# A hybrid decoder step on one core: the mixers' pieces in a new order on every engine, dt in another bank

### What is the reference?

```python
proj = rmsnorm(x, g_mix_pre) @ w_in            # -> z, xBC, dt, q, k, v
xbc  = silu(causal_conv(xBC, width 4))         # x (8 heads x 64), B and C (2 groups x 128)
dt   = softplus(dt + dt_bias)
# per chunk of 128 rows: y_diag = (C B^T * decay) (x dt); y_off = C state * decay; state = decay state + B^T (x dt)
y_ssd = group_rmsnorm((y_diag + y_off + d_skip x) * silu(z))
y_att = sliding-window attention over this and the previous 128 rows, with a sink per head
mem_k, mem_v = rmsnorm(mem) @ w_xk, rmsnorm(mem) @ w_xv
```

### What does the change do?

The common table of a chunk is replaced by five: `first`, `second` and `third` for the three chunks of a group, `memory_first` and `memory_last` for chunks 6 and 7. Some pieces of a chunk (`un`, `uT`, the second `pv`, after `first` also the second `pT`) now lie in the first quarters of the next one. `hT` is two pieces: `tT` is PE's transposes, `hT` the splits of ACT and DVE. dt's products move from bank 7 to bank 4, the last ones to its columns 384 to 407; with that `dtm` waits for DVE's copy of transposed probabilities instead of ACT's evacuation of the attention result, `cum` gets the latter wait, and `cb` of every third chunk waits for DVE's first dt step. In a memory panel with an odd number ACT evacuates tile 0 before the pieces of quarter 2. PE's wait for the constants moves from the head of its queue to `start`. `third` has a branch of its own for the last group, left out here, which differs in the rows' pieces: no `nsq`, `tT` at (5, 0) and (5, 2), `hT` at (5, 2) and (5, 3).

```diff
--- before.py
+++ after.py
@@ -80,75 +80,116 @@
     return HT_FIRST[g] + halves(g).index((t, h))
 
 
+ROWS = ("nsq", "tT", "hT", "dtm", "dtT", "dt1", "dt2", "cum")
+
+
 def mixer_walk(do):
 
     def place(at, j):
-        return lambda q: [do[what](*args) for what, *args in at.get((j, q), ())]
...
-    def chunk(c):
+        return lambda q: [do[what](*args) for what, *args in at.get((j, q), ()) if what in ROWS or 0 <= args[0] < NCH]
+
+    def first(c, g, now, new):
 
         return {
-            (0, 0): [("kq", c)],
-            (1, 0): [("sc", c, 0)], (1, 2): [("xT", c)], (1, 3): [("cb", c)],
...
+            (0, 0): [("tT", *now[3]), ("tT", *now[4]), ("hT", *now[3]), ("cv0", c + 1, 0)],
+            (0, 1): [("tT", *now[5]), ("kq", c), ("un", c - 1), ("hT", *now[4]), ("hT", *now[5])],
+            (0, 2): [("cv0", c + 1, 4), ("sc", c, 0), ("tap", c + 1, 1)],
+            (1, 0): [("uT", c - 1), ("pv", c - 1, 1)],
+            (2, 0): [("den", c, 0), ("xT", c)], (2, 1): [("cb", c), ("seg", c)], (2, 3): [("pT", c, 0)],
+            (3, 0): [("zT", c)],
+            (3, 2): [("tap", c + 1, 2), ("sc", c, 1)],
+            (3, 3): [("tap", c + 1, 3), ("yd", c), ("den", c, 1)],
+            (4, 0): [("cvt", c + 1), ("yo", c)], (4, 3): [("pv", c, 0)],
+            (5, 0): [("xc", c + 1)], (5, 2): [("cs", c), ("usq", c)],
+    def second(c, g, now, new):
+        return {
+            (0, 0): [("cv0", c + 1, 0)],
+            (0, 1): [("pT", c - 1, 1), ("cv0", c + 1, 4), ("un", c - 1), ("kq", c)],
+            (0, 3): [("tap", c + 1, 1), ("pv", c - 1, 1), ("gates", c)],
+            (1, 0): [("uT", c - 1), ("sc", c, 0)],
+            (1, 1): [("xT", c), ("tap", c + 1, 2), ("den", c, 0), ("cb", c)],
+            (1, 3): [("seg", c)],
+            (2, 1): [("nsq", 3 * g + 3)], (2, 3): [("pT", c, 0)],
+            (3, 0): [("sc", c, 1)], (3, 1): [("zT", c), ("yd", c), ("yo", c)], (3, 3): [("tap", c + 1, 3), ("den", c, 1)],
+            (4, 0): [("pv", c, 0)], (4, 1): [("usq", c)], (4, 2): [("gates", c + 1), ("cvt", c + 1)], (4, 3): [("cs", c)],
+            (5, 1): [("xc", c + 1)], (5, 2): [("nsq", 3 * g + 4), ("pT", c, 1)],
+        }
+    def third(c, g, now, new):
...
+        return {
+            (0, 0): [("cv0", c + 1, 0)], (0, 1): [("cv0", c + 1, 4), ("un", c - 1), ("kq", c)], (0, 3): [("tap", c + 1, 1)],
+            (1, 0): [("dtm", g), ("uT", c - 1), ("sc", c, 0), ("pv", c - 1, 1)],
+            (1, 1): [("xT", c), ("dtT", g), ("tap", c + 1, 2), ("den", c, 0), ("dt1", g), ("cb", c)],
+            (1, 3): [("dt2", g), ("seg", c)],
+            (2, 3): [("nsq", 3 * g + 5), ("pT", c, 0), ("cum", g)],
+            (3, 0): [("sc", c, 1)], (3, 1): [("zT", c), ("yd", c), ("yo", c)], (3, 3): [("tap", c + 1, 3), ("den", c, 1)],
+            (4, 0): [("pv", c, 0)], (4, 1): [("usq", c)], (4, 2): [("gates", c + 1), ("cvt", c + 1)], (4, 3): [("cs", c)],
+            (5, 0): [("tT", *new[0])],
+            (5, 1): [("hT", *new[0]), ("xc", c + 1)],
+            (5, 2): [("tT", *new[1]), ("pT", c, 1)],
+            (5, 3): [("tT", *new[2]), ("hT", *new[1]), ("hT", *new[2])],
+        }
+    def memory_first(c, g, now, new):
+        return {
+            (0, 0): [("tT", *now[2]), ("hT", *now[2])],
+            (0, 1): [("cv0", c + 1, 0), ("tT", *now[3]), ("un", c - 1)],
+            (0, 2): [("hT", *now[3]), ("cv0", c + 1, 4)],
+            (0, 3): [("kq", c)],
+            (1, 0): [("uT", c - 1), ("sc", c, 0), ("pv", c - 1, 1)],
+            (1, 1): [("tap", c + 1, 1)],
+            (1, 2): [("xT", c), ("den", c, 0), ("tap", c + 1, 2)],
+            (2, 0): [("cb", c)],
+            (3, 0): [("seg", c)], (3, 1): [("pT", c, 0), ("zT", c)], (3, 2): [("sc", c, 1)], (3, 3): [("yd", c), ("yo", c)],
+            (4, 0): [("tap", c + 1, 3)], (4, 1): [("den", c, 1)], (4, 2): [("pv", c, 0)],
+            (5, 0): [("usq", c), ("gates", c + 1)], (5, 2): [("cs", c)],
+            (6, 0): [("cvt", c + 1)],
+            (7, 2): [("un", c), ("pT", c, 1)],
+        }
+    def memory_last(c, g, now, new):
+        return {
+            (0, 1): [("uT", c - 1)], (0, 2): [("kq", c), ("xc", c)],
+            (1, 0): [("sc", c, 0)],
+            (1, 1): [("xT", c)],
+            (1, 2): [("pv", c - 1, 1), ("den", c, 0)],
+            (1, 3): [("cb", c), ("seg", c)],
+            (2, 1): [("zT", c), ("sc", c, 1)], (2, 2): [("pT", c, 0)],
+            (3, 0): [("yd", c)], (3, 2): [("den", c, 1)], (3, 3): [("yo", c)],
+            (4, 3): [("pv", c, 0)],
+            (6, 1): [("cs", c)], (6, 2): [("usq", c)], (6, 3): [("un", c), ("pT", c, 1)],
+            (7, 2): [("uT", c), ("pv", c, 1)],
+        }
+        for i, window in enumerate((first, second, third)):
+            at = {} if (g, i) == (0, 0) else window(3 * (g - 1) + i, g, halves(g), halves(g + 1))
+    for c, window in ((6, memory_first), (7, memory_last)):
+        at = window(c, 3, halves(3), ())
+        for k in range(KT):
...
@@ -628,18 +669,20 @@
             def memory(n, inner):
                 if n == MEM0:
                     hi_ahead(n + 2)
+                a, j = (n - MEM0) // KT, (n - MEM0) // 2 % 4
                 for q in range(4):
+                    if n % 2 and q == 2:
+                        act.wait_ge(S["t0_done"], ready((n - MEM0) // 2))
+                        act.activation(mem_kv[:, a, 0, 256 * j:256 * j + 256], bank[0][:, 0:256], ACT.Copy).then_inc(S["evac_done"], 1)
                     inner(q)
                 if n % 2:
-                    for t in range(2):
-                        a, j = (n - MEM0) // KT, (n - MEM0) // 2 % 4
-                        act.wait_ge(*((S["panel_done"], ready(n)) if t else (S["t0_done"], ready((n - MEM0) // 2))))
-                        act.activation(mem_kv[:, a, t, 256 * j:256 * j + 256], bank[t][:, 0:256], ACT.Copy).then_inc(S["evac_done"], 1)
+                    act.wait_ge(S["panel_done"], ready(n))
+                    act.activation(mem_kv[:, a, 1, 256 * j:256 * j + 256], bank[1][:, 0:256], ACT.Copy).then_inc(S["evac_done"], 1)
                 hi_ahead(n + 3)
 
             def dtm(g):
                 act.wait_ge(S["dtT_done"], ready(2 * g))
-                act.activation(dtr[:, 0:GW[g]], bank[7][0:64, 0:GW[g]], ACT.Copy).then_inc(S["dtr_done"], 1)
+                act.activation(dtr[:, 0:GW[g]], bank[4][0:64, 0:GW[g]], ACT.Copy).then_inc(S["dtr_done"], 1)
 
             def start():
                 for t in range(3):
@@ -708,7 +751,7 @@
                 if step == 0:
                     dve.wait_ge(S["dtT_done"], ready(2 * d + 1))
                     dve.wait_ge(S["adt_done"], ready(d - 1))
-                    dve.tensor_tensor(v3(dx), v3(bank[7]), bc(dtb[0:rows, :].rearrange("p (o n) -> p o n", o=1), [rows, chunks, 8]),
+                    dve.tensor_tensor(v3(dx), v3(bank[4][:, 384:408]), bc(dtb[0:rows, :].rearrange("p (o n) -> p o n", o=1), [rows, chunks, 8]),
                                       ALU.add).then_inc(S["dt_steps"], 1)
                     dve.wait_ge(S["dt_steps"], ready(6 * d))
                     dve.scalar_tensor_tensor(v(dna), v(dx), -1.0, v(dx), ALU.mult, ALU.min).then_inc(S["dt_steps"], 1)
@@ -899,7 +942,6 @@
         @block.tensor
...
-            def hT(t, h):
+            def tT(t, h):
                 r, g = group_rows(t), min(t // 3, 3)
                 m = ht_index(t, h)
...
                 for u in range(n):
-                    mm_ = pe.matmul(bank[7][:, 8 * u:8 * u + 8], dtr[:, P * u:P * u + P], both[:], start=True, stop=True)
+                    mm_ = pe.matmul(bank[4][:, 384 + 8 * u:392 + 8 * u], dtr[:, P * u:P * u + P], both[:], start=True, stop=True)
                 mm_.then_inc(S["dtT_done"], 1)
 
             def dtm(g):
                 w = GW[g]
                 pe.wait_ge(S["dtw_lo"], ready(2))
                 pe.wait_ge(S["cols_done"], ready(2))
-                pe.wait_ge(S["mixa_done"], ready(2 * (3 * (g - 1) + 1) + 1))
+                pe.wait_ge(S["pTv_done"], ready(2 * (3 * (g - 1) + 1) + 1))
                 for k in range(KT):
                     for m, b in enumerate((h_hi, h_lo)):
-                        mm_ = pe.matmul(bank[7][0:64, 0:w], dtw_r[:, k, :], b[:, k, 0:w], start=(k == 0 and m == 0), stop=(k == KT - 1 and m == 1))
+                        mm_ = pe.matmul(bank[4][0:64, 0:w], dtw_r[:, k, :], b[:, k, 0:w], start=(k == 0 and m == 0), stop=(k == KT - 1 and m == 1))
                 mm_.then_inc(S["dtT_done"], 1)
 
             def cum(g):
                 n = 3 if g < 2 else 2
                 pe.wait_ge(S["adt_done"], ready(g))
+                pe.wait_ge(S["mixa_done"], ready(2 * (3 * (g - 1) + 1) + 1))
                 for m, lhs in enumerate((triu, slow, ones)):
                     mm_ = pe.matmul(bank[7][:, 32 + 8 * n * m:32 + 8 * n * (m + 1)], lhs[:],
                                     adts[g % 2][:, 0:n, :].rearrange("p a n -> p (a n)"), start=True, stop=True)
@@ -987,6 +1030,8 @@
 
             def cb(c):
```

(47 more changed lines are left out.)

11 lines of the change are left out of this document (removed).

### What does the profiler show before the change?

How to read it: one execution, slowest core, us unless ns; L and a number is a source line. 1 busy time by engine, 2 the same in 40 slices (tenths; PEclk the granted TensorE clock), 3 DMA queues, 4 the chain that set the end, 5 groups by cost and what they waited for, 6 DMA issues and landing times. The chain is left out here.

```text
span 1803.2 us, 27806 instructions
## 1 busy us (share of the span) xinstructions
PE 1664.9 (92%) x10749; PEld 1573.9 (87%) x10749; DVE 887.5 (49%) x1161; ACT 752.5 (42%) x1357; POOL 229.1 (13%) x319
## 2 busy tenths in 40 slices
PE   7999888798686998999999999999999999999996
PEld 7988777677556998899978999999999999999996
DVE  3467666676443465534446444433344443355543
ACT  4555555554323454533335333333333333244432
POOL 2113223223200012212231000000000000000000
PEclk9999999899776999999999999999999999999998
DMA  6433232223326554444354544443344444355651
GB/s 188 117 106 74 66 109 61 71 82 96 117 83 185 146 151 129 120 150 138 111 170 124 165 123 128 130 143 111 105 152 128 128 141 124 110 166 170 177 166 59
DMA packets 383825, 226.27 MB, mean 125 GB/s; under 512 B 34915, under 2 KB 373967, under 8 KB 383714
## 3 DMA queue, kind: packets, MB, share of 16 engines
q1 hardware_dynamic: 379122, 208.19, 40.1%
q0 software_dynamic: 4608, 16.78, 2.6%
HBM read 215.88 MB, written 10.07 MB: 125 GB/s over the span
## 5 line engine op out<-in xcount | busy, mean ns | idle before, releaser
L2578 DVE TENSOR_TENSOR ffn_lo<-ffn_raw,ffn_hi 128x1024 fp32r<-128x1024 f32 (+1 forms) x178 | 237.3, 1333 | 360.2 <-ACT ffn_hi L2506 360.2
L2645 PE MATMUL f_bank<-next_hi,ffn_hi 128*128 128x384 f32 (+1 forms) x1056 | 343.7, 325 | 10.1 <-DVE ffn_lo L2578 8.4
L2645 PE MATMUL f_bank<-next_lo,ffn_hi 128*128 128x384 f32 (+1 forms) x1056 | 342.4, 324 | 0.0
L2645 PE MATMUL f_bank<-next_hi,ffn_lo 128*128 128x384 f32 (+1 forms) x1056 | 342.3, 324 | 0.0
L2506 ACT ACTIVATE ffn_hi<-ffn_raw 128x1024 fp32r<-128x1024 f32 (+1 forms) x178 | 203.3, 1143 | 232.8 <-PE f_bank L2645 232.8
L2645 PEld LDWEIGHTS f_bank<-next_hi,ffn_hi 128*128 128x128 f32 x1056 | 199.9, 189 | 11.3 <-issue 9.2
L2645 PEld LDWEIGHTS f_bank<-next_lo,ffn_hi 128*128 128x128 f32 x1056 | 200.0, 189 | 0.0
L2645 PEld LDWEIGHTS f_bank<-next_hi,ffn_lo 128*128 128x128 f32 x1056 | 199.8, 189 | 0.0
L2645 PE MATMUL f_bank<-f_ahi,ffn_hi 128*128 128x384 f32 (+1 forms) x528 | 171.1, 324 | 0.2 <-DVE ffn_lo L2578 0.2
L2645 PE MATMUL f_bank<-f_ahi,ffn_lo 128*128 128x384 f32 (+1 forms) x528 | 170.5, 323 | 0.0
L2645 PE MATMUL f_bank<-f_alo,ffn_hi 128*128 128x384 f32 (+1 forms) x528 | 170.5, 323 | 0.0
(11 more groups left out here) (457 smaller groups left out, 3121.4 us busy)
## 6 DMA issues: line engine op xcount, KB each, us to landing
ffn_raw<-w_gate SPq DMA_DIRECT2D x66, 512.0 KB, 3.7
ffn_raw<-w_up SPq DMA_DIRECT2D x66, 512.0 KB, 3.8
ffn_raw<-w_down SPq DMA_DIRECT2D x48, 704.0 KB, 4.5
a_raw<-w_in SPq DMA_DIRECT2D x108, 256.0 KB, 3.3
b_raw<-w_xq SPq DMA_DIRECT2D x24, 512.0 KB, 3.8
b_raw<-w_xo SPq DMA_DIRECT2D x24, 512.0 KB, 4.0
xm<-x_prompt SPq DMA_DIRECT2D x16, 512.0 KB, 4.9
ffn_raw<-cache_mem_k POOLq DMA_DIRECT2D x16, 512.0 KB, 4.9
```

The lines of the kernel that those rows point to most:

```text
L2578: dve.tensor_tensor(w_lo[:, s % 2, 0:kt], raw[:, s, 0:kt], w_hi[:, s % 2, 0:kt].bitcast(F32), ALU.subtract)\
L2645: ins = pe.matmul(out, a[:, s % 2, k, :], b[:, k0 + k, 0:w], start=(first and k == 0 and m == 0), stop=(last and k == kt - 1 and m == 2))
```

### How long did it take before?

| | us |
|---|---|
| median of three runs | 1808.37 (1806.17 to 1808.86) |
| the profiled execution | 1804.97 |
| its span, first to last instruction | 1803.2 |
| PE busy | 1664.9 (92%) |
| DVE, ACT, POOL busy | 887.5, 752.5, 229.1 |
| mean granted TensorE clock | 0.963 |

### What was predicted before the run?

PE was taken to bound the kernel, with 70 us of idle time and low clock to win. Less 21 left gives 49, the other bound 29; the middle, 39 off the median, gave 1769 us, range 1752 to 1797.

### What happened to the run time?

Change in run time: -2.9%.

The changed kernel takes 1757.66 us (four runs, 1751.97 to 1760.2) against 1808.61 before: ratio 0.9714, interval 0.9687 to 0.9742, so 51 us or 2.9% faster. Forecast were 1769 and a gain of 39; the range held the time.

A forecast was written before the change was run, and what follows sets the result against it.

The forecast's parts named there:

- What can be won: Over the nine mixer stretches, PE idle 49.6 us plus 20.6 us lost to the lower clock: 70 us.
- What stays: Waits and low clock left in the mixers after the change, from dt, heads, small ones, memory panels and end: 21 us.
- The walk through the queues: Following each engine's queue through the new order with measured durations; with no wait overlooked, a gain of 49 us.
- heads: First panels of later groups: stalls of 2.35 and 3.3 us, each with 1.7 us of lower clock.
- memory panels: Evacuation wait of 7.6 us goes, 0.5 stays; first one stalls 3.7 plus 1.7 clock, keys late; last chunk keeps 0.6.
- dt and the small ones: First group's dt chain keeps 0.6 of 8.1 us; small waits: 0.3 at cb, 0.4 in chunk 3, 1.0 in chunk 4.
- the end: PE waits 3.5 us for the stage's last store whatever the order, about 3.1 of it inside the stretch.
- Probabilities: PE's 11.7 us waiting for POOL's scaling go with DVE's earlier sum; 0.4 stays in chunk 3, 1.0 in chunk 4.
- New rows: Head wait of 3.53 us goes, but late splits queue on ACT behind conv products and q/k copies; wins next to nothing.
- DVE's pace: Rival: DVE cannot exceed 72% busy, so chunks 1, 2, 4 and 6 stay; gain 14, 1794 us; chance 0.17.
- Collisions: Rival: each of 16 POOL scalings delays a low part PE needs, losing 57 us; 8 slower, 1816 us; chance 0.07.
- The order does not bite: Rival: ACT's place in the panel cycle decides all waits, which only move; within 3 us, 1808 us; chance 0.03.

The follow-up runs named there:

- b1: Changed kernel with late row splits and key copies ahead of the conv products at both heads and in the first memory panel: 1755.5 us, ratio 0.9714.
- c4: Changed kernel with splits and keys ahead of conv products at the two heads only, xc behind the splits before the memory panels: 1751.29 us, ratio 0.9683.
- The loads: Changed kernel with extra DVE work: xc four times over, 1784.9 us (0.9879); or the first product of each tap twice, 1771.47 us (0.9798).
- the three parts: Kernel before with earlier memory evacuation, earlier den and earlier last dt steps together: 1796.75 us, ratio 0.9938.

### Why was the prediction right, and where not?

*What can be won:* 70 us predicted as idle time and low clock, and the stage gave 52.8 of them. *What stays:* 21 us predicted; measured 15.5 idle and 3.5 of clock, 19. The walk through the queues was right within 2 us, in part by luck, since its terms miss both ways: heads 9.05 against 8.5, memory panels 6.5 against 3.1, dt and the small ones 2.3 against 0.7, the end 3.1 against 3.5, and 3.1 that it did not have (state 1.6, weights 1.3, 0.2). Chunks 3, 4 and 5 took 39.2, 37.2 and 38.5 us where near 38, 36 and 38 were said.

*The sum:* here the size was off. I took the middle between the walk's 49 and the 29 that the best old chunk's 2.9 us of idle time suggested. That row was no floor: chunk 1 now shows 40.0 us busy of 40.0. The 10 us withheld for overlooked waits, which measured 3.1, are nearly the whole miss, 51 against 39. Halfway between two bounds was no reasoned size; the range held the time near its fast end.

*Probabilities:* predicted gone but for 0.4 and 1.0; measured no wait of PE for POOL's scaling, but 1.6 for the state in the second half, where DVE is late. That den's place carries it in the new order is shown by the 22 to 25 us when it is put back. That the 11.7 us would go because of den's place alone, as my wording of the cause had it, is refuted by the single part: 6 of them went, and the kernel was 5 us slower.

*dt:* predicted 0.6 left, 0.3 at cb; measured none at cum and 0.7 at cb. (The walk's 2.7 + 4.2 + 3.1 is 10.0 and not 10.3, so its own figures left 0.9.) The other bank was costed at nothing and is worth nothing.

*New rows:* predicted stalls of 2.35 and 3.3 in the middle of the panel, each with 1.7 of clock. Measured there 1.45 and 1.3, and 0.8 and 1.4 before the transposes, which the walk did not have; the low clock came at the second head alone, 3.5 us. The mechanism (late splits queue behind conv products and keys on ACT) is right: with the splits ahead (b1) PE waits there for the keys instead. So is its worth, next to nothing: the old place gives a time that is no longer.

*Memory panels:* predicted 3.7 and low clock before the first scores. Measured 1.7 before the panel and 1.0 before the scores, no low clock. What failed here is what is late: not ACT's keys first, but DVE's last split, behind an xc of 2.06 us (1.2 undisturbed, here beside POOL's k_rr products) and a copy:

```profile
337.73 2.06 DVE L813 SCALAR_TENSOR_TENSOR k_xc<-xm 128x1024 f32<-128x1024 f32 x1
...
340.91 0.67 DVE L741 TENSOR_TENSOR a_hlo<-bank,a_hhi 128x512 fp32r<-128x512 f32 x1
```

PE goes on at 341.68, and with xc behind the splits (c4) this wait is gone, though another of 2.0 us follows a panel later. The evacuation's 7.6 went as forecast; but alone it won nothing in the old order, and in the new one undoing it brings back 2.2 us of waits.

*Rivals.* DVE's pace as priced, a ceiling at 72%, is refuted by 95% and 97%. The loads show what is true of it: beyond this order DVE has little room. Collisions as priced (16 x 3.6 us on PE) did not occur, though they became more. The scaling's mean rose from 2.06 to 2.34 us (the prediction's 1.89 is the undisturbed one), and three products of DVE stretched. Before:

```profile
L797 DVE TENSOR_TENSOR k_mm<-k_mm,k_cbm 128x512 f32<-128x512 f32 x16 | 10.3, 684 | 0.2 <-ACT k_mm L581 0.2
L793 DVE TENSOR_TENSOR k_xdt<-k_xs,d_dt 128x512 f32<-128x512 f32 x8 | 5.5, 684 | 0.3 <-ACT k_xs L571 0.3
L758 DVE SCALAR_TENSOR_TENSOR k_zs<-k_tz,a_proj 128x512 f32<-128x512 f32 x8 | 5.4, 681 | 1.3 <-ACT k_tz L556 1.3
```

After:

```profile
L501 POOL TENSOR_TENSOR k_sc<-k_sc,k_ri 128x1024 f32<-128x1024 f32 x16 | 37.4, 2341 | 172.8 <-DVE k_ri L870 161.2 <-ACT k_xs L612 11.5
...
L840 DVE TENSOR_TENSOR k_mm<-k_mm,k_cbm 128x512 f32<-128x512 f32 x16 | 14.5, 945 | 0.0
L801 DVE SCALAR_TENSOR_TENSOR k_zs<-k_tz,a_proj 128x512 f32<-128x512 f32 x8 | 13.9, 1732 | 0.0
L836 DVE TENSOR_TENSOR k_xdt<-k_xs,d_dt 128x512 f32<-128x512 f32 x8 | 13.2, 1647 | 0.0
```

These three grew by 20 us together; DVE's busy time grew by 21. Most of it hides: PE has no wait for mm or xdt. Some does not. In chunk 4 zs takes 2.38 us beside a scaling, the state stands behind it, and PE waits 1.15 us until 299.00:

```profile
294.92 2.79 POOL L501 TENSOR_TENSOR k_sc<-k_sc,k_ri 128x1024 f32<-128x1024 f32 x1 [6.16 <-DVE k_ri L870]
```

```profile
295.87 2.38 DVE L801 SCALAR_TENSOR_TENSOR k_zs<-k_tz,a_proj 128x512 f32<-128x512 f32 x1
```

The long xc ahead of the first memory panel is the other. The rule of the Trainium skill ("SBUF — State Buffer", Who interferes with whom), by which a DVE operation with two SBUF inputs and a GpSimd one that reads SBUF shut each other out, agrees with this pair: zs ends 0.54 us after the scaling, within 0.15 of its undisturbed 0.68. Whether a collision costs is decided by what stands behind it.

*The order does not bite:* of the parts alone in the old order only the evacuation fits that (1 us); dt's won 8, den's lost 5. It is false of the whole.

What stays open is which combination of places makes the 39 us of the stage beyond the three parts. Taking parts out tells that the bank and the early transposes are not among them and that den's place is, in the new order; xT, seg, the transposition's earlier place, the second halves and the tails were not tried singly.

### What carries over to other kernels?

When an engine in the lead waits at many places in one cycle, its waits can be a chain of alternatives: taking one away lets it arrive earlier at the next, and a single edit can test as worthless or harmful. Price such a change by all idle time of the stage, clock loss included, and walk the whole cycle's queues with measured durations. Here the walk was nearer than a floor taken from an old row; that is one case. Undo parts in the new order as well as doing them in the old one, for the two values can differ in sign, and say what else differs between the two tests. Where a part is small, compare the stage in the profiles and not the whole launch.
